# Spreading the rows of 16x16 diagonal blocks by a DRAM round trip instead of TensorE products

### What does this kernel compute?

```python
a_low = jnp.where(strict, jnp.einsum("bhnid,bhnjd->bhnij", kb, k) * decay, 0.0)
lower = a_low + jnp.eye(c, dtype=a_low.dtype)
rhs = jnp.concatenate([v * beta[..., None], kb * jnp.exp(gc)[..., None]], axis=-1)
sol = lax.linalg.triangular_solve(lower, rhs, left_side=True, lower=True,
                                  unit_diagonal=True)
```

### What was edited?

Once VectorE has made the block (now held as column, matrix), GpSimd stores it to a DRAM tensor, waits until it has landed, and reads it back with eight loads for rows 7 to 14 (16 partitions each, 8 rows of 256 elements for every partition, 1 MB in all) and eight for rows 1 to 6 (96 elements of each row). VectorE waits for the first eight ahead of row 14, and for the other eight ahead of row 6, and eliminates from SBUF. The `chooser` copy, `blk_hi`, `blk_lo` and the chooser products are gone.

```diff
@@ TensorE
-                def spread_rows(*slots):
...
-                            row = BLK - 2 - 2 * j - i
-                            for part in (blk_hi, blk_lo):
-                                mm = pe.matmul(bank(DB + j)[:, i * 256:(i + 1) * 256], chooser[:, row - 1], part,
-                                               start=part is blk_hi, stop=part is blk_lo)
-                        done(mm, DB + j)
-                spread_rows(0, 1, 2, 3)
...
-                spread_rows(4, 5, 6)
...
+                yield from pause(7)
@@ ScalarE
-                act.activation(chooser.rearrange("p k (b i) -> p k b i", i=BLK),
...
@@ VectorE
-                dve.tensor_tensor(blk, blk_pairs[:, :, 0:BLK], blk_pairs[:, :, BLK:], ALU.add).then_inc(made, 1)
-                dve.wait_ge(made, base_made + 3)
-                dve.tensor_copy(blk_hi, blk.rearrange("p x c -> p (x c)")).then_inc(sem("block_parts"), 1)
-                dve.wait_ge(sem("block_parts"), g * 2 + 1)
-                dve.tensor_tensor(blk_lo, blk.rearrange("p x c -> p (x c)"), blk_hi.bitcast(F32), ALU.subtract
-                                  ).then_inc(sem("block_parts"), 1)
+                dve.tensor_tensor(blk.rearrange("p c x -> p x c"), blk_pairs[:, :, 0:BLK], blk_pairs[:, :, BLK:], ALU.add
+                                  ).then_inc(made, 1)
...
+                def eliminate(*rows):
+
+                    for row in rows:
+                        n = base_made + 3 + 2 * (BLK - 2 - row)
+                        spread = far_rows[:, row - ROWS_FAR, 0:row] if row >= ROWS_FAR else near_rows[:, row - 1, 0:row]
+                        dve.wait_ge(made, n)
+                        dve.tensor_tensor(blk_term[:, 0:row], spread, blk[:, row:row + 1].broadcast_to([P, row, 16]), ALU.mult
+                                          ).then_inc(made, 1)
+                        dve.wait_ge(made, n + 1)
+                        dve.tensor_tensor(blk[:, 0:row], blk[:, 0:row], blk_term[:, 0:row], ALU.add).then_inc(made, 1)
...
+                dve.wait_ge(sem("far_rows_spread"), 128 * (g + 1))
+                eliminate(14, 13, 12, 11)
+                yield
+                eliminate(10, 9, 8, 7)
+                yield
+                yield
+                dve.wait_ge(sem("near_rows_spread"), 128 * (g + 1))
+                eliminate(6, 5, 4, 3, 2, 1)
@@ GpSimd
+                pool.wait_ge(sem("block_step"), g * BLOCK_STEPS + 3)
+                pool.dma_start(blocks_out, blk.rearrange("p c x -> p (c x)")).then_inc(sem("blocks_out"), 16)
+                pool.wait_ge(sem("blocks_out"), 16 * (g + 1))
+                rows_of = blocks_out.rearrange("(b k) y -> b k y", k=BLK)
+                for b in range(P // BLK):
+                    pool.dma_start(far_rows[BLK * b:BLK * b + BLK].rearrange("p k c x -> p k (c x)"),
+                                   rows_of[b:b + 1, ROWS_FAR:BLK - 1].broadcast_to([BLK, 8, 256])).then_inc(sem("far_rows_spread"), 16)
+                for b in range(P // BLK):
+                    pool.dma_start(near_rows[BLK * b:BLK * b + BLK].rearrange("p k c x -> p k (c x)"),
+                                   rows_of[b:b + 1, 1:ROWS_FAR, 0:96].broadcast_to([BLK, 6, 96])).then_inc(sem("near_rows_spread"), 16)
```

More of the change, by code:

```diff
@@ L39 @@
 GATE_K = 56
-BLOCK_STEPS = 3 + 3 * 7 + 1
+BLOCK_STEPS = 3 + 4 * 7 + 1
+ROWS_FAR = 7
 G_G, G_GC, G_EGC, G_EKD, G_BETA, G_NEG = 0, 2, 4, 6, 8, 10
@@ L98 @@
 ORDER = (1, 0, 2)
-DA, DD, DAV, DF, DG, DH, DB, DI = 0, 4, 6, 8, 12, 16, 18, 25
+DA, DD, DAV, DF, DG, DH, DI = 0, 4, 6, 8, 12, 16, 18
 V_LEVEL, Q_LEVEL = 0, 1
@@ L108 @@
 A_KT1 = A_DN2 + DD
-DMA0, DMA2 = DF, DB
+DMA0, DMA2 = DF, DI
 A_MIX0 = A_DN2 + DMA0 + 4
@@ L176, in encoder_trunk @@
         dn = ExitStack()
-        over_r1 = ExitStack()
-        rounded = sb(over_r1, "rounded", [P, 4352], F32R)
-        over_r1.close()
         r1 = sb(dn, "r1", [P, 6192])
@@ L277, in encoder_trunk @@
         blk_pairs = r1[:, 5376:5888].rearrange("p (x c) -> p x c", x=16)
[L278 to L282, removed]
+        blk = r1[:, 4672:4928].rearrange("p (c x) -> p c x", c=BLK)
+        blk_term = r1[:, 5120:5376].rearrange("p (c x) -> p c x", c=BLK)
+        far_rows = r1[:, 2048:4096].rearrange("p (k c x) -> p k c x", k=8, c=BLK)
+        near_rows = r1[:, 4096:4672].rearrange("p (k c x) -> p k c x", k=6, c=6)
+        blocks_out = nc.dram_tensor("blocks_out", (P, 256), F32, kind="Internal").ap()
         NTodd = Y[:, 0].rearrange("p (d x) i -> p d (x i)", d=2).rearrange("p d (x i) -> p d x i", x=8)
@@ L801, in deltanet @@
                 yield
-                def spread_rows(*slots):
[L805 to L810, removed]
-                            row = BLK - 2 - 2 * j - i
-                            for part in (blk_hi, blk_lo):
-                                mm = pe.matmul(bank(DB + j)[:, i * 256:(i + 1) * 256], chooser[:, row - 1], part,
-                                               start=part is blk_hi, stop=part is blk_lo)
-                        done(mm, DB + j)
-                spread_rows(0, 1, 2, 3)
-                yield
-                yield
-                yield
-                spread_rows(4, 5, 6)
[L822 to L825, removed]
+                yield from pause(7)
                 two_of = lambda t, d, c: t[:, d, 2 * c:2 * c + 2, :].rearrange("p x j -> p (x j)")
@@ L1325, in deltanet @@
                 act.wait_ge(sem("silu_done"), g * 3 + 2)
-                act.activation(chooser.rearrange("p k (b i) -> p k b i", i=BLK),
-                               ident.rearrange("p (b k) -> p k b", k=BLK)[:, 1:BLK - 1].unsqueeze(3)
-                               .broadcast_to([P, BLK - 2, P // BLK, BLK]), ACT.Copy).then_inc(sem("rows_chosen"), 1)
                 yield
@@ L1996, in deltanet @@
                 values_taps(3)
                 yield
-                eliminate(0, 1)
+                dve.wait_ge(sem("far_rows_spread"), 128 * (g + 1))
+                eliminate(14, 13, 12, 11)
                 yield
-                eliminate(2, 3)
+                eliminate(10, 9, 8, 7)
                 yield
                 yield
-                eliminate(4, 5, 6)
+                dve.wait_ge(sem("near_rows_spread"), 128 * (g + 1))
+                eliminate(6, 5, 4, 3, 2, 1)
                 yield
-                dve.wait_ge(made, base_made + 3 + 21)
@@ L2006, in deltanet @@
-                dve.tensor_tensor(blk, blk, cst[:, C_DIAG:C_DIAG + BLK].unsqueeze(1).broadcast_to([P, 16, BLK]), ALU.add
+                dve.wait_ge(made, base_made + 3 + 28)
+                dve.tensor_tensor(blk, blk, cst[:, C_DIAG:C_DIAG + BLK].unsqueeze(2).broadcast_to([P, BLK, 16]), ALU.add
                                   ).then_inc(made, 1)
@@ L2010, in deltanet @@
                     dve.tensor_tensor(XL[:, d].rearrange("p m h (b c) -> p (m h) b c", c=BLK),
-                                      blk[:, 8 * d:8 * d + 8].unsqueeze(2).broadcast_to([P, 8, P // BLK, BLK]),
+                                      blk[:, :, 8 * d:8 * d + 8].rearrange("p c x -> p x c").unsqueeze(2)
+                                      .broadcast_to([P, 8, P // BLK, BLK]),
                                       cst[:, C_BLOCK:C_BLOCK + P].rearrange("p (b c) -> p b c", c=BLK).unsqueeze(1)
```

### What does the profiler show before the change?

One profiled execution on the slowest core, in us unless ns is written; L12 is line 12 of the kernel. 1 busy time (PEld: TensorE's weight loads), 2 busy tenths in 40 slices (PEclk: granted clock), 3 DMA queues, 4 the chain that ended last, 5 costly groups with the idle time before them and its releaser, 6 DMA issues.

```text
span 2287.1 us, 33236 instructions
## 1 busy us (share of the span) xinstructions
PE 2267.3 (99%) x10565; PEld 1889.2 (83%) x10565; DVE 1446.8 (63%) x2465; ACT 1267.9 (55%) x2303; POOL 360.5 (16%) x698
## 2 busy tenths in 40 slices
PE   9999999999999999999999999999999999999997
PEld 7888888888888888888888888888888888888886
DVE  6678788787766555555655655566555555566554
ACT  6566475574456544455554555546565444556544
POOL 0010100000332410013421100021233000242100
PEclk9999999999999999999999999999999999999999
DMA  9655365464577766677766675667777666777665
GB/s 335 182 157 161 114 168 139 137 186 117 172 209 213 219 204 194 195 203 220 218 209 206 203 218 157 167 206 222 211 220 216 198 193 195 212 220 211 204 194 158
DMA packets 253035, 443.84 MB, mean 194 GB/s; under 512 B 38124, under 2 KB 40045, under 8 KB 252781
## 3 DMA queue, kind: packets, MB, share of 16 engines
q1 hardware_dynamic: 231709, 420.15, 62.7%
q0 software_dynamic: 20480, 21.01, 2.8%
q10 hardware_dynamic: 720, 1.06, 0.1%
HBM read 419.00 MB, written 2.10 MB: 184 GB/s over the span
## 4 chain that ended last, share of the span: by engine, by line
PE 93%; DVE 3%; ACT 1%; DMA 1%; issue 1%; POOL 1%; SPq 0%; POOLq 0%; ACTq 0%; DVEq 0%
PE pair L566 29%; PE pair L568 29%; PE pair L567 29%; PE aux L766 3%; PE aux L577 2%; DVE w_lo L1601 1%; DVE r L1946 1%; PE aux L813 0%; DMA raw<-in_dn_w_in 0%; POOL xn_late L2427 0%; DVE attnT L1940 0%; DVE projections L1846 0%; ACT r L1323 0%; PE aux L697 0%; PE aux L714 0%
## 5 line engine op out<-in xcount | busy, mean ns | idle before, releaser
L1601 DVE TENSOR_TENSOR w_lo<-raw,w_hi 128x512 fp32r<-128x512 f32 x1536 | 1025.2, 692 | 640.4 <-ACT w_hi L1064 636.9
L1064 ACT ACTIVATE w_hi<-raw 128x512 fp32r<-128x512 f32 x1536 | 945.7, 633 | 803.4 <-DMA raw<-in_ffn_w 630.4
L566 PE MATMUL pair<-w_hi,xT 128*128 128x512 f32 x1984 | 781.6, 394 | 4.2 <-DVE w_lo L1601 1.9
L568 PE MATMUL pair<-w_hi,xT 128*128 128x512 f32 x1984 | 772.9, 390 | 0.0
L567 PE MATMUL pair<-w_lo,xT 128*128 128x512 f32 x1984 | 772.4, 389 | 0.0
L566 PEld LDWEIGHTS pair<-w_hi,xT 128*128 128x128 f32 x1984 | 372.6, 188 | 84.2 <-issue 3.4
L568 PEld LDWEIGHTS pair<-w_hi,xT 128*128 128x128 f32 x1984 | 372.4, 188 | 78.4
L567 PEld LDWEIGHTS pair<-w_lo,xT 128*128 128x128 f32 x1984 | 372.8, 188 | 74.6
L566 PE MATMUL pair<-w_hi,hid_hi 128*128 128x512 f32 x1012 | 393.8, 389 | 0.1
L568 PE MATMUL pair<-w_hi,hid_lo 128*128 128x512 f32 x1012 | 393.7, 389 | 0.0
L567 PE MATMUL pair<-w_lo,hid_hi 128*128 128x512 f32 x1012 | 393.7, 389 | 0.0
(11 more groups left out here) (255 smaller groups left out, 1164.6 us busy)
## 6 DMA issues: line engine op xcount, KB each, us to landing
raw<-in_ffn_w SPq DMA_DIRECT2D x1024, 256.0 KB, 3.2
raw<-in_dn_w_in SPq DMA_DIRECT2D x208, 256.0 KB, 2.9
raw<-in_tok_w_out SPq DMA_DIRECT2D x128, 256.0 KB, 3.2
raw<-in_gm_w_in SPq DMA_DIRECT2D x112, 256.0 KB, 2.9
xn_late<-xn_late POOLq DMA_DIRECT2D x640, 32.0 KB, 3.0
raw<-in_mem_w_kv SPq DMA_DIRECT2D x64, 256.0 KB, 3.3
r<-in_mem_columns SPq DMA_DIRECT2D x8, 256.0 KB, 5.4
h<-in_x_columns SPq DMA_DIRECT2D x8, 256.0 KB, 5.6
```

The lines of the kernel that those rows point to most:

```text
L566: pe.matmul(acc, act_hi[:, kt, tokens], w_hi[:, slot], start=start, stop=False)
L568: mm = pe.matmul(acc, act_lo[:, kt, tokens], w_hi[:, slot], start=False, stop=last and k == 1)
L1064: act.activation(w_hi[:, slot], raw[:, slot], ACT.Copy).then_inc(hi_ready, 1)
L1601: dve.tensor_tensor(w_lo[:, slot], raw[:, slot], w_hi[:, slot].bitcast(F32), ALU.subtract).then_inc(tiles_split, 1)
```

### How fast was the old version?

| | |
|---|---|
| time, median of 3 | 2287.87 us (2287.43 to 2288.89) |
| profiled execution, its own time | 2289.45 us |
| its span in the trace | 2287.1 us |
| mean granted clock of TensorE | 0.998 |
| TensorE matmul busy | 2267.3 us, 99% |
| VectorE busy | 1446.8 us, 63% |
| ScalarE busy | 1267.9 us, 55% |
| GpSimd busy | 360.5 us, 16% |
| chooser products (line 813) | 84 matmuls of 128x256, first at 194.2, last at 512.9 us |
| DMA | 443.84 MB, mean 194 GB/s |

### What was predicted before the run?

The prediction took TensorE, busy 99% of the span, to bound the kernel. It summed 2287.9 + 4 (two groups 2 us longer each, the third near even) + 1 = 2293 us, range 2280 to 2315.

### What happened to the run time?

Run time went up by 0.96%.

The changed kernel takes 2309.7 us (median of 3, 2309.11 to 2311.13), the kernel before 2287.87 us: 21.8 us or 1.0% slower, ratio 1.0096 with a 95% interval of 1.0082 to 1.011.

A forecast was written before the change was run, and what follows sets the result against it.

The forecast's parts named there:

- The chooser products lie on the path and cost 10.0 us: TensorE's chooser products in three head groups: 3.34 us each, 10.0 us in all; without them the kernel would end at 2278.
- The trip ends behind the elimination's start, in VectorE's queue: VectorE would wait at the elimination for GpSimd's rows, splitting no tile until then; next tile ready at 205.9, not 202.2.
- The trip takes 12 us, the rows come 4 us late: GpSimd's store 1 + 3, eight loads 8 x 0.5 + 3, 1 more: 12 us; rows at 202, 4 late.
- The loads cost 1 us of landing beside the weight stream: In GpSimd's trip, 1 us was added for a megabyte landing beside the weight stream.
- TensorE stands for 3 us in each of two groups, the third near even: TensorE would want a tile at about 202.7 and stand 3 us, returning the gain; third group near even, gap 3 us wider.
- VectorE hardly catches up, another 2 us a group: VectorE, nearly always busy after its wait, would cost about another 2 us; two groups 2 us longer each.
- the near rows cost little: The loads of the six near rows have more time before VectorE needs them and would cost little; no size given.
- The last 1 us of the forecast's sum: The closing + 1 in 2287.9 + 4 + 1 = 2293 us, given without a stated source.
- The bad tail, 2310: GpSimd's loads costing 1 us or more each to issue, for 2310 us and over; no separate chance given.
- the likeliest case: The whole kernel at 2293 us; slower was given 0.48, within 0.2% 0.25, faster 0.27.
- The low side, rows within 9 us of the block: Loads come within 9 us, VectorE doesn't wait, each group keeps 2 to 3 us: 2280 us; chance of faster 0.27.

### Why was the prediction right, and where it was wrong?

The main cause of the measured 21.8 us: each head group brings 1.3 MB of loads (1 MB of rows 7 to 14, the far rows, and 0.3 MB of rows 1 to 6, the near rows) onto DMA engines that the weight stream already keeps about 60% busy. They are full for 16 us, so the rows and the weight tiles both land late. Without the transfers the kernel took 2284.3 us; with the transfers but no wait of VectorE on the loads 2298.3, 14.0 more; with the wait 2309.7, another 11.4. The two overlap, so the split depends on the order in which they are taken away.

- *The chooser products lie on the path and cost 10.0 us; without them the kernel would end at 2278 if nothing else moved.* They are gone, but with the whole trip left out the kernel took 2284.3 us, 3.5 less than before, and 2280.9, 7.0 less, with the old layout. The new layout makes VectorE place the blocks in 3.8 instead of 2.36 us a group. In the third group the premise was wrong too: 8 of its 28 products ran while TensorE would have waited for VectorE, and the chain of waits of the kernel before has 2.83 us of them, not 3.34, so 9.5 us in all. VectorE, 47.3 us busy in 55 before, is the likely taker of part of what is left (TensorE's waits for its tiles were 4.4 us with the old layout, 2.8 before); the rest stays open. The Trainium skill, SBUF — State Buffer, section Door 1: The DMA port swizzle, says that consecutive reads within a 16-byte line go at full speed and each new line costs extra. The placing now reads the block in steps of 64 bytes, and its 3.8 instead of 2.36 us agree with that in direction.
- *The trip ends behind the elimination's start, in VectorE's queue, and splits no tiles meanwhile.* The first half is right: in each of the three groups VectorE reached the elimination before the rows and stood (9.2, 9.0 and 7.9 us), and TensorE stood behind it. That the trip would split no tiles for a while was right too (none from 198.2 to 210.5).
- *The trip takes 12 us, the rows come 4 us late.* This is the term that was mis-sized. From the finished block at 190.3 to the landed rows at 207.4 it took 17.1 us, and the rows came 9.2 late. Store and issues came near (0.78 + 2.77, then 3.85); a landing of 3.0 us with 1 us for the megabyte was the miss. It took 9.4 us from the last far issue (198.0). The landing of 32 KB transfers stood in for that of 128 KB ones, eight deep, beside a weight stream that filled 0.61 to 0.64 of the engines. With half the far bytes the wait was 5.3 us and the kernel 11.3 us faster than the changed one; with the near loads held back, or with 16 different sources, it took 2311.9 and 2311.3 us. The Trainium skill, DMA: Bandwidth & Descriptors, section Anatomy of one DMA, fits a single transfer from GpSimd as 2.0 us plus its bytes at 436 GB/s, which would be an estimate of 2.3 us for 128 KB. The 6.7 us measured here, eight in flight beside the weights, are far from that.
- *The loads cost 1 us of landing beside the weight stream, and the stream itself loses nothing.* It did lose: weight tiles landed in 8.9 us instead of 2.9, and with the transfers made but no wait of VectorE on the loads the kernel took 14.0 us more than without transfers. It was the term missing from the sum. The Trainium skill, DMA: Bandwidth & Descriptors, section Queues, rings and completion order, says that each DMA engine takes turns between the queues that have work for it. The trace agrees in direction, with weights at 8.9 us instead of 2.9 while GpSimd's queue had work.
- *TensorE stands for 3 us in each of two groups, the third near even.* It stood for 8.45, 8.3 and 8.6 us. In the third group VectorE has 2.6 us more to do between the finished block and the elimination, but VectorE stood there for 7.9 us all the same: the store landed only 4.9 us after its issue, and the far rows 8.7 us after their last load was issued. When TensorE would want the tile was right (202.7 forecast, 202.8 measured).
- *VectorE hardly catches up, another 2 us a group; the near rows cost little.* The first didn't come: beside the three long stalls TensorE waited 2.3 us for VectorE's tiles from 185 to 560, as before the change. The second was right as a wait, since VectorE never stood for the near rows; what their 0.3 MB add to the traffic wasn't measured alone. The last 1 us of the forecast's sum had no row behind it.
- *Nothing was said of TensorE's clock.* After each stall it began at 1.2 GHz: 2.8, 1.6 and 2.1 us, 6.5 of the 21.8. The Trainium skill, TensorE: Matmul & The Clock Gate, section Part 1: The HAM clock gate, has the two levels and the fall after idling. The trace agrees (0.50 from 208 to 216). With the transfers made but no wait of VectorE on the loads, TensorE stood for 2.5 us at most, and the clock fell once in the three groups, for 1.5 us lost.
- *The bad tail, 2310, was put down to loads that take GpSimd 1 us or more to issue.* The number came, the mechanism did not: a load took 0.48 us to issue.

So direction and range held, with the likeliest case 17 us too low. That the time lay within the range is partly luck: its upper end rested on a mechanism that didn't occur, and the two that brought the time there, full DMA engines and the lower clock, were not in the sum. The low side, rows within 9 us of the block, never came near.

### What carries over to other kernels?

Before moving work from a busy engine to the DMA engines, price it against the room that these have in that very stretch: bytes added over bandwidth left, and what the stream already there loses meanwhile, not the latency of one transfer taken elsewhere. Then look for which in-order queue will hold the wait, and what else that queue feeds. A long stall of TensorE costs more than its length: stalls of 8.3 to 8.6 us cost a further 1.6 to 2.8 us here at the lower clock.

### What did the runs show of the hardware?

- Two DMA queues on the same engines slow each other: with 1.3 MB of GpSimd's loads in flight, 256 KB weight loads landed in 8.9 us instead of 2.9, and 8.2 when VectorE didn't wait. With 0.8 MB it was 5.5.
- Sixteen partitions reading the same 8 KB of DRAM took as long (6.7 us) as reading 16 different stretches (6.6 us).
- The same VectorE operation, two of 128x1024, took 3.8 us with its block operand read at a step of 16 elements, and 2.36 us with the operand dense.
- TensorE's granted clock was 1.00 when it stopped at 202.8, read 0.68 over 206 to 208 and 0.50 from there to 216, and was at 1.00 again from 218. In the run in which VectorE didn't wait for the loads it read 0.83 over 530 to 540, behind idle times of 1.84 us (until 521.1) and 2.15 us (until 529.2).
